# Seven block products in the last MLP of a two-block transformer kernel, and shifted side work in the MLP before it

### What does this kernel compute?

```python
def _mlp(h, w1, w2):
    return jnp.square(jax.nn.relu(h @ w1)) @ w2

# end of each layer i of the second block (i = 0 and 1 are layers 2 and 3 of the kernel)
x = x + gx2 * _mlp(_modulate(_rms(x, norm_mlp_g[i]), sx2, cx2), mlp_w1[i], mlp_w2[i])
if not last:
    ctx = ctx + gc2 * _mlp(_modulate(_rms(ctx, norm_mlp_g[i]), sc2, cc2), mlp_w1[i], mlp_w2[i])
```

### Which lines change?

In layer 3, the first 8 inner tiles stay plain, the next 20 go down by seven block products in five groups of four (256 columns each), and the last 4 are plain again. Weights of the first two pairs of each group get buffers of their own (WX). VectorE forms the weight sums of the first three pairs between the up jobs, and those of the fourth behind the reads of the second pair. Up jobs use PSUM banks 2 and 3, so the first product of a group doesn't wait for them. In layer 2 the modulation products (S_ADA) are spread over other up tiles, and in its last plain group the part of the next normalization called gained_low runs one output tile later. The functions of the seven products now serve both layers: `blk` holds the layer's jobs, `blk.half` is 384 or 256, and `blk.plain` is the first plain tile behind the groups.

```diff
-S_GROUPS = 7
-
...
     found = [("up", t) for t in range(8)]
-    for g in range(S_GROUPS):
+    for g in range(groups):
...
+        left = groups - 1 - g
+        found += [("up", t) for t in range(8 + 4 * g, 12 + 4 * g)] if left > 1 else [("up", 4 * groups + 2 - 2 * left + u) for u in range(2)]
...
-for _t, _n in zip(range(2, 32), (2, 2, 1, 1, 1, 1) + (1, 1, 2, 1) + (1, 1, 1, 2) + (2,) * 12 + (0, 2, 2, 2)):
+for _t, _n in zip(range(2, 32), (2, 2, 2, 1, 1, 0) + (1, 1, 2, 1) + (1, 2, 2, 2) + (2,) * 12 + (0, 0, 2, 2)):
...
+    add("s_mlp", len(seven_product_jobs(S_GROUPS[2])), 2, "u", 40, ctx=True, gate=5)
...
+    add("s_mlp", len(seven_product_jobs(S_GROUPS[3])), 3, "u", 56, gate=5)
+    add("down", KT, 3, "h", h + KT, nk=4, group=S_GROUPS[3], last=True, gate=5)
     assert adas[-1] == NADA
     return phases, j0
 
...
+        WX = [(at("WXH0", [7, 2, P], A_CT, F32R), at("WXL0", [7, 2, P], A_ADA, F32R)),
+              (at("WXH1", [7, 2, P], A_B + 28 * KB, F32R), at("WXL1", [7, 2, P], A_B + 35 * KB, F32R))]
...
+        def units(blk, q, low, *at):
+
+            if blk.ctx or q % 4 >= 2:
+                return (WLU if low else WHU)[(slice(None), blk.pair_slot(q)) + at]
+            return WX[q % 4][low][(slice(None),) + at]
+
+        def s_up_banks(blk, t):
+
+            if blk.ctx:
+                return PAIR[t % 2][:, P:P + T], PAIR[t % 2][:, P + T:P + TC]
+            return BANK[2 + t % 2][:, 0:T], None
...
                 def pair_hi(q):
                     g, d = divmod(q, 4)
-                    j, slot = down_job(q), pair_slot(q)
-                    if d >= 2:
+                    j = blk.down_job(q)
+                    if not blk.ctx and d < 2:
+                        act.wait_ge(S("pe_job"), (blk.down_job(q - 4) if g else blk.up_job(4)) + 1)
+                    elif not blk.ctx and g == blk.groups - 1:
+                        act.wait_ge(S("pe_job"), (blk.up_job(blk.plain + 1) if d == 3 else blk.down_job(blk.plain - 5)) + 1)
+                    elif not blk.ctx:
+                        act.wait_ge(S("pe_job"), blk.up_job(4 * g + 1 + 2 * d) + 1)
+                    elif d >= 2:
                         act.wait_ge(S("pe_job"), j - 1)
-                    elif g == 6:
-                        act.wait_ge(S("pe_job"), (up_job(29) if d else down_job(23)) + 1)
+                    elif g == blk.groups - 1:
+                        act.wait_ge(S("pe_job"), (blk.up_job(blk.plain + 1) if d else blk.down_job(blk.plain - 5)) + 1)
                     else:
-                        act.wait_ge(S("pe_job"), up_job(4 * g + 5 + 2 * d) + 1)
+                        act.wait_ge(S("pe_job"), blk.up_job(4 * g + 5 + 2 * d) + 1)
                     raw_landed(act, j)
-                    act.activation(WHU[:, slot, 0:3], RAW[:, j % 2, 0:6].rearrange("p (a b) n -> p a b n", b=2), ACT.Copy)\
+                    act.activation(units(blk, q, 0, slice(0, 3)), RAW[:, j % 2, 0:6].rearrange("p (a b) n -> p a b n", b=2), ACT.Copy)\
...
-                        if n % 4 < 3:
+                        if not blk.ctx and n % 4 < 3:
+                            if n % 4 == 0:
+                                pair_hi(n + 3)
+                        elif n % 4 < 3:
...
-                            pe.wait_ge(S("s_tile_lo"), again("s_tile_lo", 2 * g + 2))
-                            pe.wait_ge(S("s_comb_lo"), again("s_comb_lo", 2 * g + 2))
-                            pe.wait_ge(S("bank_read"), up_job(28 if g == 6 else 4 * g + 6) + 1)
+                            pe.wait_ge(S("s_tile_lo"), blk.again("s_tile_lo", 2 * g + 2))
+                            pe.wait_ge(S("s_comb_lo"), blk.again("s_comb_lo", 2 * g + 2))
...
                     for k in range(2):
-                        for m, (w, x) in enumerate(((WHU, HCh), (WHU, HCl), (WLU, HCh))):
-                            mm = pe.matmul(s_bank(q, role), w[:, slot, unit, k], x[:, comb, k], start=k == 0 and m == 0 and name in S_OPENS,
+                        for m, (w, x) in enumerate(((0, HCh[blk.layer]), (0, HCl[blk.layer]), (1, HCh[blk.layer]))):
+                            mm = pe.matmul(s_bank(blk, q, role), units(blk, q, w, unit, k), x[:, comb, k], start=k == 0 and m == 0 and name in S_OPENS,
                                            stop=k == 1 and m == 2 and name in S_CLOSES, skip_group_check=True)
                     mm.then_inc(S("pe_job" if name == "P3" else "s_prod"), 1)
 
...
-                        pe.wait_ge(S("s_read"), again("s_read", s_read_count(S_JOBS[n - 1][1] // 4, "P4", 2)))
+                    behind = n > 0 and blk.jobs[n - 1][0] == "down"
+                    pe.wait_ge(S("lo_done"), blk.up_job(t) + 1)
+                    if not blk.ctx and t < 2:
+                        pe.wait_ge(S("bank_read"), blk.j0 - 1 + t)
+                    elif behind and blk.ctx:
+                        pe.wait_ge(S("s_read"), blk.again("s_read", s_read_count(blk.jobs[n - 1][1] // 4, "P4", 2)))
                     else:
-                        pe.wait_ge(S("bank_read"), up_job(t - 2) + 1)
+                        pe.wait_ge(S("bank_read"), blk.up_job(t - 2) + 1)
                     for k in range(KT):
...
+                jl = i * 4 + u
+                behind = p["kind"] == "down"
+                if behind and jl:
+                    gained_low(p, jl - 1)
                 if sq % 8 == 7:
-                    gained_low(p, i * 4 + u)
+                    gained_low(p, jl)
...
-                gained_low(p, i * 4 + u)
+                if not behind:
+                    gained_low(p, jl)
...
+                        dve.wait_ge(S("s_read"), blk.again("s_read", s_read_count(g - 1, {"P1": "P2", "P6": "P4", "P7": "P5", "P3": "P3"}[name], d)))
+                    bank = s_bank(blk, q, S_PRODUCTS[name][2])
+                    if half == 0 or not blk.ctx:
+                        cols = slice(half * blk.half, (half + 1) * blk.half)
+                        ins = dve.scalar_tensor_tensor(out=XT[:, m, cols], in0=bank, scalar=gate_of(m), in1=XT[:, m, cols],
                                                        op0=ALU.mult, op1=ALU.add)
                     else:
...
-                        if d < 2:
+                        if blk.ctx and d < 2:
+                            weights(n + 2)
+                        if not blk.ctx and d == 1:
                             weights(n + 2)
...
+                    if not blk.ctx and 4 <= n < blk.plain and u:
+                        weights(4 * g + u - 1)
```

More of the change, by code:

```diff
@@ L123, with __init__, again, up_job @@
 }
-def again(name, n):
-    return SEEN[name][1] + n
+class SevenProducts:
+    def __init__(self, layer, j0):
+        self.layer, self.j0, self.ctx = layer, j0, layer == 2
+        self.groups = S_GROUPS[layer]
+        self.jobs = seven_product_jobs(self.groups)
+        self.up = {t: n for n, (kind, t) in enumerate(self.jobs) if kind == "up"}
+        self.down = {q: n for n, (kind, q) in enumerate(self.jobs) if kind == "down"}
+        self.half = (TC if self.ctx else T) // 2
+        self.plain = 4 * self.groups
+        self.end = j0 + len(self.jobs)
+        self.before = 0 if layer == 2 else S_GROUPS[2]
+    def again(self, name, n):
+        per = {"s_prod": 24, "s_read": 28, "s_raw_hi": 4, "s_raw_lo": 4, "s_weights": 4, "s_hidden": 4, "s_plain_hi": 0}.get(name, 2)
+        more = 4 if self.before and name in ("s_hidden", "s_plain_hi") else 0
+        return SEEN[name][1] + self.before * per + more + n
+    def up_job(self, t):
+        return self.j0 + self.up[t]
+    def down_job(self, q):
+        return self.j0 + self.down[q]
+    def pair_slot(self, q):
+        return (q + (q // 4 == self.groups - 1)) % 2
 S_ADA = {}
-for _t, _n in zip(range(2, 32), (2, 2, 1, 1, 1, 1) + (1, 1, 2, 1) + (1, 1, 1, 2) + (2,) * 12 + (0, 2, 2, 2)):
+for _t, _n in zip(range(2, 32), (2, 2, 2, 1, 1, 0) + (1, 1, 2, 1) + (1, 2, 2, 2) + (2,) * 12 + (0, 0, 2, 2)):
     S_ADA[_t] = tuple(range(144 + sum(map(len, S_ADA.values())), 144 + sum(map(len, S_ADA.values())) + _n))
@@ L174, in plan @@
     add("res2", 8, 2, "o", 16, ctx=True, gate=2)
[L176 to L183, removed]
+    add("s_mlp", len(seven_product_jobs(S_GROUPS[2])), 2, "u", 40, ctx=True, gate=5)
     adas.append(NADA)
-    add("down", KT, 2, "h", h, nk=4, ctx=True, group=S_GROUPS, last=True, gate=5)
+    add("down", KT, 2, "h", h, nk=4, ctx=True, group=S_GROUPS[2], last=True, gate=5)
     h += 4
@@ L191, in plan @@
     add("res2", 8, 3, "o", 24, gate=2)
-    mlp(3, 56, h, False)
+    add("mlp_up", KT, 3, "u", 56, group=0)
+    add("down", KT, 3, "h", h, group=0, last=False, gate=5)
+    add("s_mlp", len(seven_product_jobs(S_GROUPS[3])), 3, "u", 56, gate=5)
+    add("down", KT, 3, "h", h + KT, nk=4, group=S_GROUPS[3], last=True, gate=5)
     assert adas[-1] == NADA
@@ L548, in build @@
         for p in PHASES:
-            if p["kind"] in ("res", "res2", "s_mlp") or (p["kind"] == "down" and p["group"] == 0):
```

(139 more changed lines are left out.)

209 lines of the change are left out of this document (100 added, 109 removed).

### What does the profiler show before the change?

One profiled execution on the slowest core, in us unless ns is written; L12 is line 12 of the kernel. 1 busy time (PEld: TensorE's weight loads), 2 busy tenths in 40 slices (PEclk: granted clock), 3 DMA queues, 4 the chain that ended last, 5 costly groups with the idle time before them and its releaser, 6 DMA issues. The chain is left out here.

```text
span 2765.8 us, 37521 instructions
## 1 busy us (share of the span) xinstructions
PE 2716.5 (98%) x13862; PEld 2329.8 (84%) x13862; DVE 1719.3 (62%) x2721; ACT 1119.5 (40%) x1795; POOL 1178.7 (43%) x589
## 2 busy tenths in 40 slices
PE   7999999999999999999999999999999999999999
PEld 5887788888777788887999999999998877888887
DVE  7757577865465689996424688888863577432111
ACT  4334533334465533334323433333343348433222
POOL 3542654445522644445322444434445233344443
PEclk9999999999999999999999999999999999999999
DMA  7450255542521255543111323334222131222222
GB/s 284 152 207 23 92 185 195 197 170 92 180 75 50 91 187 193 195 171 107 60 61 54 115 100 107 122 138 138 84 84 77 61 103 58 69 92 99 92 99 91
DMA packets 92577, 328.43 MB, mean 119 GB/s; under 512 B 10372, under 2 KB 11140, under 8 KB 92296
## 3 DMA queue, kind: packets, MB, share of 16 engines
q1 hardware_dynamic: 81216, 287.04, 29.9%
q10 hardware_dynamic: 11208, 39.33, 4.2%
HBM read 322.67 MB, written 2.10 MB: 117 GB/s over the span
## 5 line engine op out<-in xcount | busy, mean ns | idle before, releaser
L746 POOL TENSOR_TENSOR WL<-RAW,WH 128x1024 fp32r<-128x1024 f32 (+1 forms) x364 | 898.5, 2471 | 1224.1 <-ACT WH L1063 687.9
L1138 ACT ACTIVATE WH<-RAW 128x1024 fp32r<-128x1024 f32 x164 | 172.6, 1052 | 207.1 <-PE pair L2050 151.5
L1063 ACT ACTIVATE WH<-RAW 128x1024 fp32r<-128x1024 f32 (+1 forms) x169 | 175.8, 1042 | 126.3 <-DMA RAW<-in_wst 64.1
L2612 DVE SCALAR_TENSOR_TENSOR XT<-pair,GATE,XT 128x512 f32 (+1 forms) x92 | 69.0, 750 | 226.3 <-PE pair L2050 191.9
L2431 DVE CUSTOM_DVE_ANT_0 ADA<-ADA,CB 128x1024 f32<-128x1024 f32 x80 | 141.0, 1766 | 100.5 <-DMA ADA<-in_ast 98.4
L2050 PE MATMUL pair<-Hh,WH 128*128 128x512 f32 x432 | 168.5, 390 | 2.2 <-DVE Hl L905 2.2
L2050 PE MATMUL pair<-Hl,WH 128*128 128x512 f32 x432 | 168.1, 389 | 0.0
L2050 PE MATMUL bank<-U1l,WH 128*128 128x512 f32 x432 | 168.1, 389 | 0.0
L2050 PE MATMUL pair<-Hh,WL 128*128 128x512 f32 x432 | 168.1, 389 | 0.0
L2050 PE MATMUL bank<-U1h,WL 128*128 128x512 f32 x432 | 168.1, 389 | 0.0
L2050 PE MATMUL bank<-U1h,WH 128*128 128x512 f32 x432 | 168.1, 389 | 0.0
(11 more groups left out here) (539 smaller groups left out, 7260.1 us busy)
## 6 DMA issues: line engine op xcount, KB each, us to landing
RAW<-in_wst SPq DMA_DIRECT2D x386, 512.0 KB, 3.2
ADA<-in_ast SPq DMA_DIRECT2D x144, 512.0 KB, 4.5
ADA<-in_ast ACTq DMA_DIRECT2D x48, 512.0 KB, 4.2
NB<-in_nbias ACTq DMA_DIRECT2D x8, 768.0 KB, 4.3
XT<-in_xt SPq DMA_DIRECT2D x8, 256.0 KB, 13.1
STRIP<-in_strip ACTq DMA_DIRECT2D x8, 256.0 KB, 2.6
CB<-in_cb ACTq DMA_DIRECT2D x4, 512.0 KB, 4.8
RAW<-in_wst SPq DMA_DIRECT2D x8, 256.0 KB, 2.6
```

Of the source, the lines that this page charges most:

```text
L746: pool.tensor_tensor(WL[:, s4, 0:nk], RAW[:, s2, 0:nk], WH[:, s4, 0:nk].bitcast(F32), ALU.subtract)\
L1063: act.activation(WH[:, u, 0:nk], RAW[:, u % 2, 0:nk], ACT.Copy).then_inc(S("hi_done"), 1)
L1138: act.activation(WH[:, c % 4], RAW[:, c % 2], ACT.Copy).then_inc(S("hi_done"), 1)
L2612: ins = dve.scalar_tensor_tensor(out=flat(XT[:, ds(jl, 1)]), in0=bank[:], scalar=gate_of(jl), in1=flat(XT[:, ds(jl, 1)]), op0=ALU.mult, op ...
```

### What were the times without the change?

| | |
|---|---|
| time, median of 3 runs (lowest to highest) | 2767.07 us (2767.06 to 2767.62) |
| the profiled execution's own time | 2767.59 us |
| its span | 2765.8 us |

### What happened to the run time?

Run time went up by 1.1%.

The changed kernel takes 2797.37 us (median of 4 runs, 2794.14 to 2802.37) where the kernel before takes 2767.35: a ratio of 1.0111, 95% interval [1.0099, 1.0124]. It is 30 us slower. The trace puts nearly all of it into the last MLP: that began at 2430.42 us and the span ended at 2765.8, 335.4 us later; now it runs from 2428.23 to 2796.7, which is 368.5 us, 33.1 more.

The account below looks back on a forecast made before the run. TensorE was taken to bound both MLPs; 1.5 us gained in the last MLP (7.7 less 5 to 7 of stalls) plus 5 in the third made 6.5 us, so 2760.5 us, between 2750 and 2769.

Parts of the forecast that it names:

- the price of a product: Last MLP: 840 products of 256 columns at 0.120 us replace 480 of 512 at 0.226, 7.7 us less.
- the strongest way to lose: Last MLP: 256-column products run at their weight loads' pace, 0.135 us, costing 12.6 us more: 2773 us; slower had chance 0.12.
- the named stalls: Last MLP, each group: about 0.9 us at the first up tile behind it, 0.4 at a late first-bank read.
- 1.5 us of gain in the last MLP: Last MLP: what was left of the 7.7 us saved by narrower products after stalls in five groups.
- stalls of 5 to 7 us in five groups: Last MLP: rounding on ACT and GpSimd and a late bank read give back 5 to 7 us over five groups.
- the gain in layer 2: Third MLP: modulation product leaves the first down group's front, saving a 2.91 us wait and 1.7 of clock: 4.6, perhaps 1 more.

### Why was the prediction wrong?

The forecast was a gain of 6.5 us, to 2760.5 us, and the kernel became 30 us slower. The main cause is that VectorE, between the groups of block products of the last MLP, is held up by GpSimd's subtractions. Many of its weight and hidden sums start beside a subtraction, end only after it, and take 1.9 to 2.6 us instead of 0.42. VectorE then reads the first product of a group out of its bank late, and TensorE, which needs the bank, stops for 2.2, 4.1 and 4.0 us in groups 2 to 4 and for 6.5 us in the fifth; behind these stops its granted clock was 0.60, 0.50, 0.50 and 0.50. With fills that read nothing in place of the subtractions, and all queues in the same order, the kernel took 2775.1 us instead of 2797.4; with fills that kept GpSimd longer than the subtractions did, 2781.1. In both the stops of groups 2 to 4 were gone, and 4.4 us of that of the fifth were left: there only two up tiles stand ahead of the group, and in all three kernels VectorE stands idle for 5.0 to 6.1 us in front of the third pair's sums, until their weights land or GpSimd is done with the first pair.

1. **Right: the price of a product.** The forecast was 0.120 us for 256 columns; they start 0.12 us apart at full clock. The weight loads, named as the strongest way to lose (0.135 us a product), did not bound it. So the work itself did shrink by 480 x 0.2267 - 840 x 0.120 = 8.0 us.

2. **Right in size, too cheap: the named stalls.** About 0.9 us was given to the first up tile behind a group and 0.4 to a read behind the fourth pair's sums. They show as 0.74 and 0.28 us in every group. But a wait costs about 0.26 us more than it shows: around one that shows as 0.28 us two products started 0.55 and 0.22 us after the one before, instead of 0.12 each. There are twenty waits in the last MLP.

3. **The step that failed: VectorE's work in front of a group had no price at all.** The forecast left 1.5 us of gain in the last MLP, which became a loss of 33.1 us. It took stalls of 5 to 7 us in five groups from GpSimd's and ScalarE's rounding and from VectorE's sums of the fourth pair. It did not ask whether VectorE, with three pairs' weight sums, two sets of hidden sums and all bank reads in one queue, comes to the first read in time when GpSimd subtracts beside it. VectorE was busy for 41.6 of 49.9 us there, and the waits for this read show as 17.2 us in all. The trace of before had the warning in layer 2: of the four sums with the same 256 columns the first took 1.227 us on average between 1600 and 1690 us, the others 0.415 to 0.425. Two of the four:

```profile
L2827 DVE TENSOR_TENSOR SS<-RAW 128x256 f32<-128x256 f32 x7 | 8.6, 1227 | 0.0
...
L2828 DVE TENSOR_TENSOR SS<-RAW 128x256 f32<-128x256 f32 x7 | 2.9, 415 | 0.0
```

The ledger of the last MLP, in us: waits as shown 27.9, their unseen part 20 x 0.26 = 5.2, lower clock 7.7, fewer columns -8.0; together 32.8 of the 33.1 measured. The unseen part and the clock's share are estimates from these traces: 0.26 us is taken from the starts in item 2, and the clock's 7.7 us are what is lost over the stretch from a group's first to its second bank wait, which took 10.62 us in group 1, before any long wait, and 12.11, 12.74, 13.11 and 12.25 us in groups 2 to 5.

4. **Wrong as well: the gain in layer 2.** Taking the modulation product from the tile in front of the first group was to bring 4.6 us or more, because it would move to a later tile and VectorE's read would come forward. With the edits of layer 2 alone the kernel took 2766.8 us beside 2766.5, a ratio of 1.0003 [0.9993, 1.0012]. The edit doesn't do what the forecast says: it moves this product to an earlier up tile, so VectorE has as much to do before the read as it had. In the trace of that kernel the read comes at 1614.36 us, 1.9 us later than before, since the last weight sum now fell beside a GpSimd subtraction and took 1.99 us instead of 0.42. The wait at the first group went from 2.91 to 2.19 us, but a wait for GpSimd's weights before it went from 0.27 to 0.92, and one of 1.62 us came up in front of the up tile ahead. Two more products did leave the last group, and the wait of 1.46 us in front of it went, as forecast; but they went to tiles in front of the third group, and a wait of 1.9 us came up there.

5. **How the loss splits.** The order in VectorE's queue counts as well as exclusion: with only the third pair's sums moved behind the first pair's reads the kernel took 2784.9 us. With this order and two fills for each subtraction it took 2770.3 us, ratio 1.0014 [1.0004, 1.0024]. That kernel has full clock there and no wait longer than 1.5 us, and is still not faster. In one group of 43.67 us three waits that show as 0.28 to 0.29 us cost about 1.6 us, which is all that seven half-width products save over plain ones (43.5 - 41.9 us). Besides, TensorE still waits 1.5 us for weights in front of the fifth group.

What stays open: a kernel with full arithmetic and no exclusion was not tried, so the 22 us are the price of GpSimd's reads as two fills for each subtraction show it, with tiles that also came free about a fifth sooner; three fills, with which they came free later than in the changed kernel, bound it from the other side at 16 us. The fills also make the low parts zero, but the clock doesn't hang on that: with full arithmetic and only the third pair's sums moved it was 1.00 from 2590 to 2700 us. Nor was any run made with the fifth group alone given more up tiles.

### What carries over to other kernels?

When a change turns TensorE work into sums on other engines, lay out the queue of the engine that frees the banks, and price its operations by what they take beside the neighbour that runs at the time, not alone: a group whose mean is three times that of its equals is the place to look. A saving of a few per cent per group must be set against the number of new waits, and each costs more than the trace shows as idle. When work is moved away from a late operation, see in the queue's order that it no longer stands ahead of it, and look at what the operation behind it then runs into.

### What did the runs show of the hardware?

- VectorE's tensor_tensor with both inputs in SBUF and a GpSimd subtraction do not overlap: a sum of 256 columns took 0.41 to 0.43 us alone, and up to 2.6 us when it started beside a subtraction, until about 0.3 us after the subtraction's end. VectorE's read of a bank with one SBUF input kept 0.47 to 0.48 us throughout, and the sums took 0.42 us beside GpSimd's fills, which only write. The Trainium skill, "SBUF — State Buffer", section "Who interferes with whom", says each of these three, and the runs agree.
- 256-, 384- and 512-column products with new weights each start 0.120, 0.173 and 0.227 us apart at full clock. Behind the wait of 6.51 us the granted clock was 0.50 for 3.7 us, and 256-column products came 0.213 us apart (17 of them recorded). Behind waits of 0.28 to 0.74 us it stayed at 1.00; behind one of 2.18 us it was 0.60 over the next 4.3 us. With the third pair's sums moved it also stayed at 1.00 behind waits of 1.50 us. The length of one wait does not settle it: behind the wait of 4.11 us for weights in front of the fifth group the next products came 0.12 us apart in the changed kernel and 0.21 us apart with the third pair's sums moved.
- A GpSimd fill of 128 x 1024 float32 took 0.96 us on average, a subtraction of the same size 2.40 to 2.51 us.
